# A two-layer hybrid decoder trunk on 8 cores: the gates' low-rank projection in four column groups of TensorE

## The edit

The 128 weight columns of the gates' product (of which 16 are used) become 32. The eight matmuls of a duo go to four groups of 32 columns of the array: chunk k writes PSUM partitions 32j to 32j+31 with j = k mod 4, so that four partial sums of two chunks each stand below each other. ScalarE takes all 128 partitions to `gaT`, multiplied by a column that is 1 on the first 16 rows of each group and 0 on the others, and with a bias that is 1 on row 16 of each group. The second factor stands in `wa2b` four times, at rows 32j, and its bias at row 16, so that the following product (L705) adds the partial sums.

```diff
-for _nm, _n in (("tri", 128), ("fac", 8), ("gamc", 2), ("invf", 24), ("one", 1)):
+for _nm, _n in (("tri", 128), ("fac", 8), ("gamc", 2), ("invf", 24), ("one", 1), ("gsc", 1), ("gbi", 1)):
...
+    r32 = np.arange(128)[:, None] % 32
+    put(CT, ct, "gsc", r32 < 16)
+    put(CT, ct, "gbi", r32 == 16)
...
-        d_small.up(e.dma_start(out=wa2b[0:16, :], in_=gla_wa2[l]), 16)
-        d_small.up(e.dma_start(out=wa2b[32:33, :], in_=gla_ba[l:l + 1, :]), 16)
+        for j in range(4):
+            d_small.up(e.dma_start(out=wa2b[32 * j:32 * j + 16, :], in_=gla_wa2[l]), 16)
+        d_small.up(e.dma_start(out=wa2b[16:17, :], in_=gla_ba[l:l + 1, :]), 16)
...
-                e.wait_ge(d_small.sem, 96 * (l + 1)); e.wait_ge(v_zero.sem, 1)
+                e.wait_ge(d_small.sem, 144 * (l + 1)); e.wait_ge(v_zero.sem, 1)
...
             for k in range(KC):
-                ins = e.matmul(ps[5][:, 0:256], Win[:, k, 2176:2304], hT[:, ga_duo(t) % 2, k, :], start=(k == 0), stop=(k == KC - 1))
+                j = k % 4
+                ins = e.matmul(ps[5][32 * j:32 * j + 32, 0:256], Win[:, k, 2176:2208], hT[:, ga_duo(t) % 2, k, :], start=(k < 4), stop=(k >= 4))
             p_ga.up(ins)
...
-            a_ga.up(e.copy(gaT[0:16, :], ps[5][0:16, 0:256]))
+            if t == -2 and l == 0:
+                e.wait_ge(d_tab.sem, 32)
+            a_ga.up(e.activation(gaT, ps[5][:, 0:256], AF.Identity, bias=gbi, scale=gsc))
...
-        chain(e, e.memset(gaT, 0.0))
-        v_zero.up(e.memset(gaT[32:33, :], 1.0))
+        v_zero.up(e.memset(gaT, 0.0))
```

More of the change, by code:

```diff
@@ L212, in build @@
     Pfirst = cbv("Pfirst").rearrange("p (g i) -> p g i", g=4)
-    tri = ct("tri"); fac = ct("fac"); gamc = ct("gamc"); invf = ct("invf"); one32 = ct("one")
+    tri = ct("tri"); fac = ct("fac"); gamc = ct("gamc"); invf = ct("invf"); one32 = ct("one"); gsc = ct("gsc"); gbi = ct("gbi")
     cstab = CB.alloc(16 * 48 * 4, F32, "p (t s i) -> p t s i", t=16, s=2)
```

## The program it belongs to

```python
D_MODEL = 1024; BATCH = 8; SEQ = 2048; DEPTH = 2
GLA_HEADS = 4; GLA_DK = 48; GLA_CHUNK = 64; GLA_GATE_RANK = 16; GLA_GATE_TAU = 16.0; D_FF = 2816

def hybrid_layer(x, ...):
    h = rms_norm(x, norm1_g) * (1 + scale1) + shift1
    proj = h @ w_in
    u_pool, r_q, r_k, r_v, r_g, g_q, g_k, g_v, g_a, g_g = jnp.split(proj, offsets, axis=-1)
    ...
    gate_logits = (g_a @ gla_wa2 + gla_ba).astype(jnp.float32)      # g_a: 16 columns of proj
    log_alpha = (jax.nn.log_sigmoid(gate_logits) / GLA_GATE_TAU).reshape(B, T, GLA_HEADS, GLA_DK)
    o_gla = unchunk(head_rms(chunked_gla(gq, gk, gv, log_alpha))) * gla_norm_g
    ...
    mixed = jnp.concatenate([y_pool, y_ret, y_gla], axis=-1) @ w_out
    x = x + gate1 * mixed
    h = rms_norm(x, norm2_g) * (1 + scale2) + shift2
    u = causal_depthwise_conv(h @ w_up, conv_w, conv_b)
    a, g = jnp.split(u, 2, axis=-1)
    return x + gate2 * ((jax.nn.silu(g) * a) @ w_down)
```

## The kernel as it stood

| | |
|---|---|
| time, median of 2 runs | 1628.76 us (1628.34 to 1629.18) |
| the profiled execution: time, span | 1626.78 us, 1625.6 us |
| spans of the 8 cores | 1611.0 to 1625.6 us |
| granted TensorE clock, mean of each core | 0.994 to 0.999 |
| TensorE matmuls, busy | 1502.8 us (92%) |
| VectorE, ScalarE, GpSimd, busy | 1038.6, 760.4, 726.5 us (64%, 47%, 45%) |
| chain that ended last, by engine | PE 74%, DVE 12%, DMA 5%, issue 4%, ACT 3%, POOL 1% |
| the gates' product (L831) in that chain | 1% of the span |

### Its profile

How to read it: one execution, slowest core, us unless ns; L and a number is a source line. 1 busy time by engine, 2 the same in 40 slices (tenths; PEclk the granted TensorE clock), 3 DMA queues, 4 the chain that set the end, 5 groups by cost and what they waited for, 6 DMA issues and landing times.

```text
span 1625.6 us, 29196 instructions; the slowest of 8 cores (1611.0 to 1625.6 us)
## 1 busy us (share of the span) xinstructions
PE 1502.8 (92%) x10240; PEld 882.6 (54%) x10240; DVE 1038.6 (64%) x1452; ACT 760.4 (47%) x1201; POOL 726.5 (45%) x574
## 2 busy tenths in 40 slices
PE   1388999998999999999998999999999999999998
PEld 1256777775444444444445777777544444444457
DVE  6255666667777436999326666666877732898644
ACT  4244555564666324656205555656455430544432
POOL 2364433365777454776517323337344441344301
PEclk9999999999999999999999999999999999999999
DMA  9974320006666555665583000002444452644252
GB/s 274 182 193 100 53 47 15 2 1 144 152 154 150 113 119 113 146 145 132 108 148 85 2 2 2 2 2 40 88 79 78 69 91 37 115 74 77 46 165 111
DMA packets 40077, 148.59 MB, mean 91 GB/s; under 512 B 5248, under 2 KB 5632, under 8 KB 38016
## 3 DMA queue, kind: packets, MB, share of 16 engines
q0 software_dynamic: 26112, 90.27, 32.2%
q1 hardware_dynamic: 13392, 54.10, 10.2%
q10 hardware_dynamic: 432, 2.36, 0.4%
HBM read 228.57 MB, written 8.39 MB: 146 GB/s over the span
## 4 chain that ended last, share of the span: by engine, by line
PE 74%; DVE 12%; DMA 5%; issue 4%; ACT 3%; POOL 1%; SPq 0%; DVEq 0%; ACTq 0%; POOLq 0%
PE ps L875 28%; PE ps L668 15%; PE ps L895 12%; PE ps L677 6%; DMA arena<-ada_w 5%; DVE arena L1397 4%; PE ps L955 3%; DVE arena L1400 3%; DVE arena L1399 2%; PE ps L802 1%; PE ps L838 1%; PE ps L663 1%; PE ps L831 1%; PE ps L746 1%; PE ps L735 1%
## 5 line engine op out<-in xcount | busy, mean ns | idle before, releaser
L875 PE MATMUL ps<-arena 128*128 128x512 bf16 x2784 | 604.4, 379 | 4.6 <-DVE arena L1400 3.8
L875 PEld LDWEIGHTS ps<-arena 128*128 128x128 bf16 x2784 | 270.9, 98 | 337.1 <-issue 13.6
L587 POOL TENSOR_TENSOR arena<-arena 128x1024 bf16<-128x1024 f32 x88 | 207.9, 2363 | 278.1 <-ACT arena L1157 278.1
L668 PE MATMUL ps<-arena 128*128 128x384 bf16 (+1 forms) x1792 | 300.4, 320 | 0.4 <-issue 0.4
L1397 DVE SCALAR_TENSOR_TENSOR arena<-ps,arena 128x1023 f32<-128x1023 f32 x176 | 225.0, 1279 | 94.1 <-ACT arena L1149 94.0
L1149 ACT ACTIVATE arena<-ps,arena 128x1024 f32<-128x1024 f32 x176 | 212.5, 1208 | 145.2 <-PE ps L875 145.0
L1400 DVE SCALAR_TENSOR_TENSOR arena<-ps,arena 128x1022 f32<-128x1022 f32 x176 | 224.8, 1277 | 9.4 <-issue 0.2
L668 PEld LDWEIGHTS ps<-arena 128*128 128x128 bf16 x1792 | 171.9, 100 | 88.0 <-issue 2.7
L895 PE MATMUL ps<-arena 128*128 128x512 bf16 x924 | 201.1, 379 | 0.6 <-DVE arena L1416 0.6
L1416 DVE SCALAR_TENSOR_TENSOR arena<-ps,arena 128x512 f32<-128x512 f32 (+2 forms) x80 | 50.7, 643 | 214.1 <-PE ps L895 151.9
L895 PEld LDWEIGHTS ps<-arena 128*128 128x128 bf16 x924 | 90.4, 98 | 107.9 <-issue 1.0
(11 more groups left out here) (174 smaller groups left out, 1847.7 us busy)
## 6 DMA issues: line engine op xcount, KB each, us to landing
arena<-w_up POOLq DMA_DIRECT2D x88, 512.0 KB, 5.4
arena<-ada_t SPq DMA_DIRECT2D x48, 512.0 KB, 4.0
arena<-w_down POOLq DMA_DIRECT2D x32, 704.0 KB, 8.3
arena<-w_in POOLq DMA_DIRECT2D x16, 644.0 KB, 18.5
arena<-ada_w SPq DMA_DIRECT2D x16, 512.0 KB, 15.7
arena<-ada_w POOLq DMA_DIRECT2D x32, 256.0 KB, 5.5
outT<-arena SPq DMA_DIRECT2D x7, 1024.0 KB, 4.0
arena<-xT SPq DMA_DIRECT2D x6, 1024.0 KB, 13.6
```

The source lines that it names most:

```text
L587: g_act.up(e.tensor_tensor(actb[:, j, :], Y[:, j % 2, 0, :], Y[:, j % 2, 1, :], ALU.mult))
L668: ins = e.matmul(ps[bank][:, 0:c1 - c0], hT[:, c // 2 % 2, k, 128 * (c % 2):128 * (c % 2) + 128], Win[:, k, c0:c1], start=(k == 0), stop=( ...
L875: ins = e.matmul(pair(u)[:, 512 * tb:512 * tb + 512], wu[:, J % 3, k, 128 * q:128 * q + 128], src[:, k, :], start=(k == 0), stop=(k == KC ...
```

## Timing with the edit

Run time stayed within half a per cent, up by 0.42%.

The changed kernel takes 1637.17 us (median of 14 runs) against 1628.82 us (13 runs) of the kernel before. The ratio is 1.0042, 95% interval 1.0031 to 1.0052: slower by about 6.8 us. In some executions of either kernel the cores of one die run at a lower granted clock and take some per cent longer; the ratio leaves these out.

What follows compares the result with a forecast made beforehand. TensorE is nearly always busy, but where the change acts it waits for ScalarE's copy to gaT, not the gates' product. 1628.8 - 1.2 (first duos) + 1.8 (longer copy) gives about 1629.3 us, range 1625.5 to 1632.5.

Steps and rivals of the forecast that it cites:

- the shorter product would gain nothing in the steady state: Gates' product: in 14 of 16 cases the copy to gaT starts no earlier, so the saved 0.65 us gains nothing.
- The prediction's way to slower: Gates' product: groups run serially, open weight loads add up to 0.8 us each; with longer array switch 5 us, 1634 us.
- The term for the copy: ScalarE's copy to gaT, now a 128-partition activation with bias and scale from memory: +0.12 us x 15, or +1.8 us.
- more idle time of TensorE costs nothing: TensorE ahead of the product that takes gaT: idle about 1.1 us instead of 0.5, with no cost entered.
- three small loads a layer are free: Three more small weight DMAs for each layer: issued long before their use, with no time entered in the sum.
- The gain at the start: First duos of the two layers, where the gates' product is waited for: about 0.6 us each, -1.2 us.

## Looking back

### Why the change made the kernel slower, and where the prediction went wrong

The forecast was no change: 1629.3 us, between 1625.5 and 1632.5. Measured was a ratio of 1.0042, about 6.8 us slower. The change gains nothing on most of the way, because TensorE's next instruction waits for ScalarE's copy of the product's result (to `gaT`), and the copy for ScalarE's own chain, not for the shortened product. It loses by three things, in the mean of the cores: TensorE at half clock behind idle times that grew (3.7 us), the longer copy (2.8 us), and late weight loads (1.7 us). The step of the prediction that failed most is that it let TensorE idle longer at no price; it also sized the copy at 1.8 us and put the added loads at nothing.

1. **That the shorter product would gain nothing in the steady state was right.** ScalarE starts its silu when the gate projection ahead of the gates' product is done, then loads a table (1.28 us), does a dummy exponential, and only then copies to gaT. The product fell from 1.04 to 0.40 us (17.4 to 6.6 us in all), and TensorE's 14 waits for the copy rose from 7.7 to 16.7 us. With the column groups alone, under the old copy, two iterations (one pair of token tiles, which has one such product) took 34.26 us, against 34.27 before. The gain went into a wait. The Trainium skill, "TensorEngine Tiling (Array Packing)", Key Properties, says that tiles work independently and in parallel, and that a change of the tiling mode drains the engine. Eight matmuls in 0.40 us instead of 1.04 agree with the first. No run here shows the drain by itself, as the 34.26 us contain idle time that could cover it. The prediction's way to slower, that the groups run one after another (about 1634 us), comes near the measured time, but not by the mechanism.

2. **The term for the copy was too small.** It was put at +0.12 us, from another activation of 128x256 with one operand from memory (465 ns). This one has two, a bias and a scale, and took 548 ns against 346: +0.20 us. On the path 14 times that is 2.8 us; with the longer copy alone the kernel was slower by 3.0 us (2.2 to 3.9). The Trainium skill, "ScalarE: Activation LUTs", What ACT_TABLE_LOAD costs, gives 186 ns + 0.833 ns for each element of a row for an activation with immediate operands and 93 ns more for each operand read from memory; by it 256 elements with two such operands take an estimated 585 ns. The trace has 548 ns, 37 ns less; its step from the activation with one such operand to this one with two, 83 ns (465 to 548), agrees roughly.

3. **That more idle time of TensorE costs nothing was wrong.** The prediction let TensorE idle longer for the copy at no price. The longest of these idle times, in the last pair of tiles of each mixer, rose from 1.30 to 1.94 us, and behind it the granted clock was at 1.2 instead of 2.4 GHz on 9 of 16 occasions (8 cores, two layers), against none before. The same 24 matmuls then took 4.28 instead of 2.62 us: 1.66 us each time. At the 7 mixer ends of the same execution where the clock stayed full behind the same idle time, nothing of this was lost. In all, stretches at half clock rose from 2 to 20 over the 8 cores, 2.25 more on each core, or 3.7 us at 1.66 us each. With three more rounds of the product written into these idle times and into the one at the start of layer 1, none of 16 mixer ends was at half clock, 8 stretches were left instead of 20, and the kernel was 5.1 us slower than before the change instead of 6.8. That the stretches are on the path shows within single executions: layer 1's mixer took 252.7 us on cores without one and 254.3 or 254.4 us on cores with one. What decides whether half clock follows an idle time stays open, as its length alone does not: in the kernel before, TensorE was idle 1.8 to 1.9 us at two places of layer 1's mixer (at L802, which waits for VectorE) on all 8 cores, and none of these 16 was followed by half clock.

4. **That three small loads a layer are free was wrong.** They are early for their own use, but they stand on GpSimd's queue just ahead of a large load of w_down and hold it 1.45 us longer. TensorE's waits for w_down there rose from 0.4 to 2.1 us in the mean of the cores, and on three cores half clock followed. With the three loads left out of the changed kernel these waits were 0.6 us, and the kernel was 4.4 us slower than before the change (3.6 to 5.2) instead of 6.8. What exactly the loads cost stays open between 1.2 and 2.4 us, as the waits lie between 0 and 4.2 us on single cores with these loads and between 0 and 2.8 us without them.

5. **The gain at the start came out as large as forecast, but otherwise.** Forecast were 0.6 us in each layer. In layer 0 the first product took 1.87 us before and 0.62 us after, 1.2 us less. Both are longer than the 1.04 and 0.40 us elsewhere, as at half clock, though the trace's record of the clock begins only behind it. In layer 1 it gave nothing: TensorE then waited 1.39 instead of 0.81 us for ScalarE's squares, and on 6 of 8 cores ran on at half clock (1 of 8 before).

The sum with the measured terms, for a mean core: -1.2 (start) + 2.8 (copy) + 3.7 (half clock) + 1.7 (waits for w_down) = 7.0 us. The mean span of the cores rose by 7.4 us, from 1619.1 to 1626.4 us. Three of the stretches at half clock stand behind the waits for w_down, so part of the third term belongs to the loads.

A mere reordering does not free the whole gain. With the dummy exponential and its table load moved behind the copy, the kernel before the change got slower by 3.1 us, as TensorE then waited 12.4 us for the logarithm of the statistics, which ScalarE does later still. The column groups were worth 3.5 us under that order (0.32 us faster than the kernel before, against 3.14 us slower), which shows that they do gain where ScalarE's copy is not the last to come.

### What to carry to other kernels

Before shortening a product on a busy engine, look at what the next instruction that waits is released by: if it is another engine's chain which starts from an earlier event, the gain only lengthens that wait, and what the change adds to the chain is paid (0.2 us each time here). Count the operands from memory of an activation that goes on that chain. Idle time on TensorE isn't free when it grows: look at the granted clock behind it. Small loads are priced by what stands behind them in their queue.

### What the runs showed of the hardware

- Half clock came behind idle times of under 2 us in a stream that was otherwise busy. At a mixer's end it came in 0 of 16 cases after 1.3 us idle (kernel before), in 0 of 16 after 1.5 us (the longer copy alone), in 4 of 12 after 1.73 us (column groups alone, cores with a granted clock above 0.99) and in 9 of 16 after 1.93 us (the changed kernel). Each time it cost 1.66 us: 18.52 against 16.86 us to the next such product. Elsewhere 1.8 to 1.9 us of idle time were followed by none in 16 cases (kernel before, layer 1's mixer), so the length of the idle time does not decide alone.
- At the start of layer 1's mixer two idle times stand close together. With 1.4 and 0.8 us half clock followed on 1 of 8 cores (kernel before), with 1.4 and 1.4 us on 6 of 8 (the changed kernel).
- Eight matmuls of 32 weight columns and 256 moving columns, spread over four column groups, took 0.40 us, against 1.04 us for eight of 128 weight columns: a factor of 2.6, not 4.
- On ScalarE, for 128x256 out of PSUM, a plain copy took 373 ns, a logarithm with a bias from memory 465 ns, and the activation with bias and scale from memory 548 ns. If the functions themselves cost the same, which no run here separates, the second operand costs about as much as the first.
